# Repeated moving columns in the decode, score and chunk-output products of a gated-linear-attention layer

## The edit

Three groups of products read their moving operand several times through a step of zero, so that more columns pass for each weight tile. In `sample_output` one column becomes 104; the 103 added results land in columns that later products overwrite or that nobody reads. In `scores` 17 columns become 34, 68, 102 and 102 for the four sub-blocks; the loop goes over heads outside and sub-blocks inside, and its completion is signalled once for each chunk and no longer once for each sub-block. In `chunk_output` 68 columns become 136. VectorE waits for the one signal of the chunk before it masks.

```
+SPREAD = 104
@@ mask_scores
-                dve.wait_ge(att_done, NSUB * (c + 1))
+                dve.wait_ge(att_done, c + 1)
@@ sample_output
                 for k in range(DC):
-                    last = mm(pairs[2][:, 1, b * DC + k:b * DC + k + 1],
+                    q = qT[:, k // VC, NPROMPT + b:NPROMPT + b + 1]
+                    last = mm(pairs[2][:, 1, b * DC + k:b * DC + k + SPREAD],
                               samp[:, b % NBUF, k // VC, (k % VC) * P:(k % VC + 1) * P],
-                              qT[:, k // VC, NPROMPT + b:NPROMPT + b + 1], start=True, stop=True)
+                              bc(q, [P, SPREAD]), start=True, stop=True)
@@ scores
-                for i in range(NSUB):
-                    w = SUB * (i + 1)
-                    if c == 0:
-                        pe.wait_ge(dec_ready, i + 2)
-                    if c and i == 0:
-                        pe.wait_ge(att_copied, NSUB * c)
-                    for h in range(H):
-                        last = mm(pairs[2][0:w, 1, h * CH + SUB * i:h * CH + w], kd[i][:, h, c * w:(c + 1) * w],
-                                  qd[:, h, c * CH + SUB * i:c * CH + w], start=True, stop=True)
-                    last.then_inc(att_done, 1)
+                if c == 0:
+                    pe.wait_ge(dec_ready, NSUB + 1)
+                else:
+                    pe.wait_ge(att_copied, NSUB * c)
+                for h in range(H):
+                    for i in range(NSUB):
+                        w = SUB * (i + 1)
+                        at_ = h * CH + SUB * i
+                        q = qd[:, h, c * CH + SUB * i:c * CH + w]
+                        r = min(2 * i + 2, 6)
+                        last = mm(pairs[2][0:w, 1, at_:at_ + r * SUB].rearrange("p (r t) -> p r t", r=r),
+                                  kd[i][:, h, c * w:(c + 1) * w], bc(q.unsqueeze(1), [P, r, SUB]), start=True, stop=True)
+                last.then_inc(att_done, 1)
@@ chunk_output
-                    out = pairs[1][:, k // 4, (k % 4) * CH:(k % 4 + 1) * CH]
-                    last = mm(out, vtok[c % 2][:, k * P:(k + 1) * P], attS[:, c % 2, h, :], start=True, stop=(c == 0))
+                    out = pairs[1][:, k // 4, (k % 4) * CH:(k % 4 + 2) * CH].rearrange("p (r t) -> p r t", r=2)
+                    last = mm(out, vtok[c % 2][:, k * P:(k + 1) * P],
+                              bc(attS[:, c % 2, h, :].unsqueeze(1), [CH, 2, CH]), start=True, stop=(c == 0))
                     if c:
-                        last = mm(out, S[:, h, (k % VC) * P:(k % VC + 1) * P], qe[:, h, c * CH:(c + 1) * CH],
-                                  start=False, stop=True)
+                        last = mm(out, S[:, h, (k % VC) * P:(k % VC + 1) * P],
+                                  bc(qe[:, h, c * CH:(c + 1) * CH].unsqueeze(1), [P, 2, CH]), start=False, stop=True)
```

## The program it belongs to

```
def gla_recurrent(q, k, v, gk, S0):          # 8 decode samples, one step each
    S = exp(gt)[..., None] * S + kt[..., :, None] * vt[..., None, :]
    return S, einsum('bhk,bhkv->bhv', qt, S)

def step(S, inp):                            # the prompt, chunk by chunk
    qc, kc, vc, gc = inp
    bc = cumsum(gc, axis=2)
    att = einsum('bhtk,bhsk,bhtsk->bhts', qc, kc, decay)
    o = einsum('bhtk,bhkv->bhtv', qc * exp(bc), S) + einsum('bhts,bhsv->bhtv', att, vc)
    S = exp(blast) * S + einsum('bhsk,bhsv->bhkv', kc * exp(blast - bc), vc)
    return S, o
```

## Where the time went without the edit

| what | value |
|---|---|
| time, median of 3 | 884.96 us (876.13 to 885.35) |
| the profiled execution's own time | 891.28 us |
| its span | 889.5 us |
| TensorE busy | 847.5 us (95%) |
| VectorE busy | 510.1 us (57%) |
| ScalarE busy | 443.4 us (50%) |
| GpSimd busy | 227.4 us (26%) |
| HBM traffic | 183 GB/s over the span |

### Its profile

How to read it: one execution, slowest core, us unless ns; L and a number is a source line. 1 busy time by engine, 2 the same in 40 slices (tenths; PEclk the granted TensorE clock), 3 DMA queues, 4 the chain that set the end, 5 groups by cost and what they waited for, 6 DMA issues and landing times.

```text
span 889.5 us, 12569 instructions
## 1 busy us (share of the span) xinstructions
PE 847.5 (95%) x5123; PEld 772.2 (87%) x5123; DVE 510.1 (57%) x785; ACT 443.4 (50%) x651; POOL 227.4 (26%) x77
## 2 busy tenths in 40 slices
PE   4989899999999999998999999999999999999996
PEld 3788878999999999988998878887988988988985
DVE  5994824222221111239742474558788789879985
ACT  3722934443443533464621224346578577667663
POOL 4000004776875875857420000000000000000000
PEclk9957699999999999999986589999999999999998
DMA  9402914635535635455268001448889779969901
GB/s 368 112 1 85 29 48 136 248 101 185 200 132 189 195 137 189 169 185 197 90 219 296 1 3 64 166 140 309 317 293 355 283 261 359 334 218 369 320 1 50
DMA packets 39755, 163.62 MB, mean 184 GB/s; under 512 B 12616, under 2 KB 13912, under 8 KB 32144
## 3 DMA queue, kind: packets, MB, share of 16 engines
q1 hardware_dynamic: 31184, 152.19, 48.2%
q0 software_dynamic: 2528, 9.06, 2.9%
q10 hardware_dynamic: 5984, 1.54, 2.7%
HBM read 156.56 MB, written 6.22 MB: 183 GB/s over the span
## 4 chain that ended last, share of the span: by engine, by line
PE 59%; issue 12%; POOL 11%; DVE 10%; ACT 5%; DMA 1%; POOLq 0%; DVEq 0%; ACTq 0%
POOL w_lo L554 11%; PE pair L1690 6%; PE pair L2078 5%; PE pair L2073 5%; PE pair L2074 5%; PE pair L1658 4%; PE pair L1660 4%; PE pair L1659 4%; PE pair L2119 3%; PE pair L2123 3%; PE pair L2120 3%; DVE m_lo L1022 2%; PE pair L2056 2%; PE pair L2139 2%; PE pair L1723 2%
## 5 line engine op out<-in xcount | busy, mean ns | idle before, releaser
L554 POOL TENSOR_TENSOR w_lo<-ring,w_hi 128x2048 fp32r<-128x2048 f32 x45 | 206.8, 4602 | 134.2 <-ACT w_hi L729 134.2
L1022 DVE TENSOR_TENSOR m_lo<-ring,m_hi 128x1792 fp32r<-128x1792 f32 (+1 forms) x120 | 195.1, 1648 | 37.2 <-ACT m_hi L858 36.0
L858 ACT CAST m_hi<-ring 128x1792 fp32r<-128x1792 f32 (+1 forms) x120 | 166.1, 1396 | 75.1 <-PE pair L2078 56.0
L1658 PE MATMUL pair<-x_hi,w_hi 128*128 128x280 f32 x544 | 162.4, 299 | 3.5 <-DVE work L1290 2.9
L1659 PE MATMUL pair<-x_lo,w_hi 128*128 128x280 f32 x544 | 160.7, 295 | 0.0
L1660 PE MATMUL pair<-x_hi,w_lo 128*128 128x280 f32 x544 | 160.7, 295 | 0.0
L729 ACT CAST w_hi<-ring 128x2048 fp32r<-128x2048 f32 x45 | 85.8, 1906 | 70.7 <-PE pair L1660 70.7
L1658 PEld LDWEIGHTS pair<-x_hi,w_hi 128*128 128x128 f32 x544 | 104.8, 193 | 5.2 <-DVE work L1290 3.3
L1659 PEld LDWEIGHTS pair<-x_lo,w_hi 128*128 128x128 f32 x544 | 104.6, 192 | 0.1
L1660 PEld LDWEIGHTS pair<-x_hi,w_lo 128*128 128x128 f32 x544 | 104.4, 192 | 0.0
L2073 PE MATMUL pair<-m_hi,xg_hi 128*128 128x448 f32 x256 | 95.2, 372 | 0.9 <-ACT xg_lo L893 0.9
(11 more groups left out here) (363 smaller groups left out, 1417.1 us busy)
## 6 DMA issues: line engine op xcount, KB each, us to landing
ring<-in_main SPq DMA_DIRECT2D x58, 1024.0 KB, 4.9
ring<-in_up SPq DMA_DIRECT2D x64, 896.0 KB, 5.3
ring<-in_down SPq DMA_DIRECT2D x56, 512.0 KB, 4.9
work<-in_sgla POOLq DMA_DIRECT2D x8, 512.0 KB, 6.2
out_glas<-work POOLq DMA_DIRECT2D x8, 512.0 KB, 3.4
xT<-in_xT SPq DMA_DIRECT2D x1, 1120.0 KB, 5.3
out_yT<-xn ACTq DMA_DIRECT2D x4, 132.0 KB, 1.8
out_yT<-xn SPq DMA_DIRECT2D x4, 132.0 KB, 1.8
```

The lines of the kernel that those rows point to most:

```text
L554: nc.gpsimd.tensor_tensor(w_lo[i % 3][:, :, :], ring[:, i % RAW, :].rearrange("p (t m) -> p t m", m=P), w_hi[i % 3][:, :, :].bitcast(F32), ...
L858: nc.scalar.copy(m_hi[n % NHI][:, 0:size], ringf[:, at_:at_ + size]).then_inc(hi_ready, 1)
L1022: v.tensor_tensor(m_lo[:, at_:at_ + size], ringf[:, at_:at_ + size], m_hi[n % NHI][:, 0:size].bitcast(F32), ALU.subtract).then_inc(lo_read ...
L1658: mm(out, wh, hi, start=start, stop=False)
```

## Timing with the edit

Faster: a run takes 1.5% less time than it did.

The changed kernel takes 868.5 us (median of 4, 867.13 to 874.85), the kernel before 884.35 us beside it (876.13 to 885.35). The ratio is 0.9854 with a 95% interval of 0.9814 to 0.9895: faster by 12.9 us of 884.35, between 9.3 and 16.4.

A forecast was written before the change was run, and what follows sets the result against it. TensorE was taken to set the pace, mostly at half clock. Gains of 7.3, 5, up to 5.7 and about 2.5 us, minus about 1 and minus 3, summed to about 16.5 us, hence 868 us, range 858 to 880.

The forecast's parts named there:

- Full clock in the chunks: Attention chunks at full clock: the second shrinks from 16.3 to 9.0 us, giving 7.3 us; the first gives 5 us.
- The added columns cost under 1 us: In the widened products: 104 columns hide behind a 105 ns weight load, 136 slightly exceed it; under 1 us in all.
- The clock may still fall at the wait of 3 us ahead of the last decode products, minus 3 us: Ahead of 470.75 us: the wait stays and may still drop the clock for some microseconds, taking 3 us off the gain.
- Masking starts only after all scores, minus 1 us: Before the first chunk output: later masking lengthens the 0.83 us gap by about 1 us, taken off the gain.
- A half-clock stretch near 458 us, 2.5 us: Near 458 us, before the last decode records: a stretch at half clock gives about 2.5 us more.
- The stretch from the last decode records to the end of the first chunk's scores, 11.35 us, up to 5.7 us: From 470.75 to 482.10 us: these 11.35 us give up to 5.7 us if full clock holds.

## Looking back

### Why the prediction was right

**Main cause.** The change is faster because TensorE keeps its full clock through the decode and attention stage. Before, the profiled execution ran at half clock, 1.2 GHz, from about 472 to 513 us, although TensorE was listed as busy almost without a gap; after, the granted clock is 1.00 throughout. From the first decode product to the output projection the stage fell from 93.2 to 81.0 us, 12.2 us, and the times agree: ratio 0.9854, interval 0.9814 to 0.9895, or 12.9 us. It is not a matter of the two traces alone: the mean granted clock of whole executions was 0.932 to 0.957 in 19 of the kernel before and 0.970 to 0.978 in the four of the changed one.

Wider products in only one half of the stage did not do it. With the decode products alone the clock was 0.50 through nearly all the chunks, the stage took 95.2 us and the kernel 881.25 us. With the scores and chunk outputs alone it fell to 0.50 in the last decode products and came back in the first chunk; the stage took 85.8 us and the kernel 878.8 us. The kernel before took 883.6 us on that chip, and neither ratio differs from 1 by more than its interval. Wide decode products and chunk outputs were enough: with the scores, their order and their signal as before, the clock was 1.00 in all three profiled executions, and the stage took about 73 us.

The Trainium skill, "TensorE: Matmul & The Clock Gate", section "Part 1: The HAM clock gate", says that "the default state is throttled, and activity releases the throttle". The traces have just two levels, 0.50 and 1.00, which agrees, and add a warning: with the decode products alone, a stretch with TensorE listed as busy 10.00 of 10 us was granted 0.50, so a row that lists the engine as busy does not show that the clock is full.

**Time and direction.** Forecast 868 us, range 858 to 880; measured 868.5 us. That the total came this close is in part luck. The forecast gain was 16.5 us; the stage gave 12.2 and the ratio gives 12.9, while the two medians, of four executions each with a varying early clock, lie 15.9 us apart. The mechanism was right, and the parts of the sum erred both ways:

1. *Full clock in the chunks.* Forecast: 7.3 us from the second chunk and 5 us from the first. Measured: 16.30 to 11.24 us is 5.1, and 13.33 to 9.27 us is 4.1. The slower scores, below, took about 2 us out of each.
2. *The added columns cost under 1 us.* This failed. It holds for the decode products (16 records at full clock took 1.68 us before and 1.76 us after, and in both the weight loads start about 112 ns apart) and nearly for the chunk outputs (3.77 to 3.99 us for the last chunk). It does not hold for the scores: 1.64 to 3.62 us for each of four chunks, 7.9 us in all. The forecast priced columns against a weight load of 128 columns, and the score products load 17 to 68. It also passed over the reordered loop: with the new order and 17 columns the scores took 2.55 us, so 0.9 us of each 2.0 us is the order and 1.1 us the reads. With scores as before and the rest as changed, the stage from the last decode record to the output projection took 38.4 us in each of three executions, against 46.25 us in the changed kernel, at full clock both times.
3. *The third and fourth chunks.* They already ran at full clock before, so they can only lose: 9.0 to 11.25 us and 8.5 to 8.7 us, 2.5 us together. The forecast left them out; most of that is the scores again.
4. *The clock may still fall at the wait of 3 us ahead of the last decode products, minus 3 us.* It did not: the wait stayed (458.93 - 455.67 = 3.26 us), and the clock after it was 1.00. As a gap of TensorE it was misread: the 3 us are VectorE's, and TensorE stood idle for only 0.57 us, in the kernel before, where the clock fell, and in the changed one, where it did not.
5. *Masking starts only after all scores, minus 1 us.* Misread: VectorE already waited for all four signals of a chunk before the change, and the gap ahead of the first chunk output is 0.83 us in both kernels.
6. *A half-clock stretch near 458 us, 2.5 us.* From the first decode product to the last product of the input projections, 30.6 us became 27.5 us: 3.1 us.
7. *The stretch from the last decode records to the end of the first chunk's scores, 11.35 us, up to 5.7 us.* It took 8.94 us (458.93 to 467.87), so it gave 2.4 us, less than half. The records themselves gave 2.1 us, 6.08 to 4.00; the first chunk's scores, 2.65 us at half clock before and 3.62 us at full clock after, took 1.0 back.

In sum the stage gave 5.1 + 4.1 + 2.4 + 3.1 - 2.5 = 12.2 us, where 16.5 were forecast. The pair of profiles differs by 22.2 us, mainly since 8.7 us more lie ahead of the stage: the granted clock in the first 120 us, untouched by the change, was 0.80 in one execution and 0.89 in the other. That part varies from execution to execution; two executions of one and the same kernel were 10.8 us apart, all of it ahead of the last decode products, with 0.80 and 0.90 there.

**Why the order costs.** The weight loads of the scores start 15 to 62 ns apart while the number of weight columns stays the same, and about 130 to 265 ns apart where it goes from 17 to 34, from 51 to 68 or from 68 to 17; from 34 to 51 there is no such step (30 to 60 ns). The Trainium skill, "TensorEngine Tiling (Array Packing)", section "Key Properties", says that changing the tiling mode, not just the tile, drains TensorE, and under "Available Configurations" the page lists modes of 32, 64 and 128 columns. The trace agrees with that grouping; that these products change the mode was not tested by itself.

**What stays open.** Whether the score columns are ever needed for the clock: with scores in the old order the clock held in all three profiled executions, with 17 columns in the new order it fell for some 10 us in the only one. Why the clock fell there is not known. How the time divides over many executions was not measured finely enough: the kernel with the old scores has a median of 866.76 us, 1.7 us under the changed one, where its stage says 7.9.

### What to carry to other kernels

Read the granted clock beside the busy time: a stage that is 95% busy at 0.50 has up to half its time to give, and extra moving columns that hide behind a full weight load were a cheap way to get it here, once both halves of the stretch had them; the small score products between them, in their old order, could stay narrow. Price such columns product by product, since behind a load of 17 to 68 columns they are not hidden, and keep products with the same number of weight columns together. Compare stages between two fixed points of the chain before believing a difference of two profiles.

### What the runs showed of the hardware

Not expected: a change in the number of weight columns between products costs about 130 to 170 ns at full clock with 17 moving columns and up to 265 ns with 102, against 15 to 62 ns without a change; the step from 34 to 51 columns costs nothing like it (30 to 60 ns). And the first 120 us of this kernel, the same instructions each time, ran at a granted clock of 0.80 to 0.90 from one execution to the next, and the whole time moved with it by about 10 us. In the kernel before, the clock fell from 1.00 to 0.50 near 472 us although TensorE had stood idle there for only 0.57 us; the changed kernel has the same 0.57 us and keeps its clock.
